# Sums of squares and roots of a normalised projection: columns per token tile, or rows of 512 tokens

**Profiler page.** How to read it: one execution, slowest core, us unless ns; L and a number is a source line. 1 busy time by engine, 2 the same in 40 slices (tenths; PEclk the granted TensorE clock), 3 DMA queues, 4 the chain that set the end, 5 groups by cost and what they waited for, 6 DMA issues and landing times.

```text
span 1959.4 us, 40107 instructions
## 1 busy us (share of the span) xinstructions
PE 1907.1 (97%) x17761; PEld 1160.7 (59%) x17761; DVE 790.2 (40%) x1469; ACT 548.8 (28%) x1012; POOL 31.2 (2%) x48
## 2 busy tenths in 40 slices
PE   6999999999999999999999999999999999999997
PEld 4786467884778657888886353534444353534444
DVE  5853784967763477666564001001001101001003
ACT  3332653445542374555353000000100000000001
POOL 1000000000000000000000000000000000000000
PEclk8999999999999999999999999999999999999999
DMA  8314624426553394556779999999999999999993
GB/s 298 129 49 120 232 100 145 137 88 239 191 197 129 127 345 172 186 202 177 191 281 322 382 414 408 413 411 407 420 398 416 400 415 405 409 410 406 419 398 151
DMA packets 181378, 545.75 MB, mean 279 GB/s; under 512 B 6906, under 2 KB 43409, under 8 KB 164700
## 3 DMA queue, kind: packets, MB, share of 16 engines
q1 hardware_dynamic: 175776, 528.64, 70.8%
q0 software_dynamic: 3888, 12.35, 2.0%
q10 hardware_dynamic: 1548, 2.24, 0.3%
HBM read 538.35 MB, written 6.96 MB: 278 GB/s over the span
## 4 chain that ended last, share of the span: by engine, by line
PE 91%; DVE 4%; DMA 2%; ACT 2%; issue 1%; SPq 0%; DVEq 0%; PEldq 0%
PE bank L862 88%; PE bank L900 1%; DMA ring<-in_w_in 1%; DMA ring<-in_attn_w_qkv 1%; ACT ring_r L1867 1%; PE bank L1436 0%; DMA ring<-in_ff_w 0%; DVE nmax L2520 0%; PE bank L1666 0%; PE bank L988 0%; DVE ring_r L2477 0%; DVE scratch L2512 0%; DVE scratch L2514 0%; SPq L771 0%; DVE scratch L2513 0%
## 5 line engine op out<-in xcount | busy, mean ns | idle before, releaser
L862 PE MATMUL bank<-scratch,modrow 128*32 128x384 f32 (+1 forms) x3840 | 355.2, 529 | 1.0 <-PEq L1616 1.0
L862 PE MATMUL bank<-H_r,ring_r 128*128 128x256 f32 (+2 forms) x1296 | 303.7, 316 | 1.2 <-ACT H_r L1772 0.8
L862 PE MATMUL bank<-scratch_r,ring_r 128*128 128x256 f32 (+2 forms) x1280 | 278.6, 344 | 9.2 <-ACT scratch_r L2025 3.2
L862 PEld LDWEIGHTS bank<-scratch,modrow 128*32 128x32 f32 x3840 | 124.9, 110 | 224.1 <-issue 221.8
L862 PE MATMUL bank<-ring,scratch 128*32 128x256 f32 (+2 forms) x4176 | 244.9, 387 | 0.0
L862 PEld LDWEIGHTS bank<-scratch_r,ring_r 128*128 128x128 f32 (+1 forms) x1280 | 216.2, 195 | 41.5 <-issue 5.1
L862 PEld LDWEIGHTS bank<-H_r,ring_r 128*128 128x128 f32 (+1 forms) x1296 | 224.0, 190 | 19.4 <-issue 1.2
L862 PE MATMUL bank<-ring,modrow 128*32 128x512 f32 (+1 forms) x2304 | 232.8, 557 | 0.0
L3093 DVE TENSOR_TENSOR H<-H,bank 128x512 f32<-128x512 f32 (+1 forms) x48 | 29.8, 621 | 443.1 <-PE bank L862 441.2
L862 PEld LDWEIGHTS bank<-ring,scratch 128*32 128x32 f32 (+1 forms) x4176 | 135.6, 110 | 103.1 <-issue 16.8
L862 PE MATMUL bank<-H_r,scratch_r 128*128 128x512 f32 x544 | 194.6, 402 | 1.1 <-DVE H_r L2416 1.0
(11 more groups left out here) (297 smaller groups left out, 1620.5 us busy)
## 6 DMA issues: line engine op xcount, KB each, us to landing
ring<-in_moe_w SPq DMA_DIRECT2D x56, 2048.0 KB, 15.9
scratch<-in_moe_w SPq DMA_DIRECT2D x56, 1536.0 KB, 14.7
scratch<-in_moe_w SPq DMA_DIRECT2D x40, 2048.0 KB, 15.6
ring<-in_moe_w SPq DMA_DIRECT2D x40, 1536.0 KB, 14.4
ring<-in_ada_w SPq DMA_DIRECT2D x23, 2048.0 KB, 9.6
ring<-in_ff_w SPq DMA_DIRECT2D x14, 2048.0 KB, 8.5
ring<-in_w_mod SPq DMA_DIRECT2D x11, 2048.0 KB, 12.3
ring<-in_ff_w SPq DMA_DIRECT2D x8, 1792.0 KB, 8.3
```

What stands on the lines that cost most here:

```text
L862: m = nc.tensor.matmul(out_, w, x_, start=first, stop=last)
```

**Timings so far.**

| | before |
|---|---|
| median of 3 runs | 1963.44 us (1959.76 to 1964.18) |
| the profiled execution | 1961.68 us, its span 1959.4 us |
| TensorE (PE) busy | 1907.1 us, 97% |
| VectorE (DVE) busy | 790.2 us, 40% |
| ScalarE (ACT) busy | 548.8 us, 28% |
| chain that ended last | PE 91%, DVE 4%, DMA 2%, ACT 2%, issue 1% |

**Computes.**

```python
def rms_norm(x, g):
    xf = x.astype(jnp.float32)
    y = xf * lax.rsqrt(jnp.mean(xf * xf, axis=-1, keepdims=True) + EPS)
    return (y * g.astype(jnp.float32)).astype(x.dtype)

cq  = rms_norm(p[..., OFF_MLA_Q:OFF_MLA_Q + MLA_Q_RANK], q_norm)     # 256 features
ckv = rms_norm(pkv[..., L_MLA_KV:L_MLA_KR], kv_norm)                 # 128 features
q = rms_norm(p[..., OFF_GQA_Q:OFF_CONV].reshape(B, T, GQA_HEADS, GQA_HEAD_DIM), q_norm)        # 6 heads of 64
k = rms_norm(pkv[..., L_GQA_K:L_GQA_V].reshape(B, T, GQA_KV_HEADS, GQA_HEAD_DIM), k_norm)      # 2 heads of 64
```

**Modification.** The squares become the moving operand and a table of 32 columns the stationary one. Each product gives 32 output partitions, one strip of a bank, with all tokens along the free axis; the table column decides in which row of the strip the mean lands. Squares with a common strip add up in it. ScalarE and VectorE then work on rows of up to 512 tokens over all partitions, and the spread is a product of an identity column, broadcast, with the rows of roots. The sums of the convolution keep their old form. The sums of squares also wait for the landing of the table's rest, which the old form waited for one group later.

```diff
+T_SUM, T_ALL = 3184, 3280
+SUM_Q, SUM_KV, SUM_HEADS, SUM_HEADS_LOW = 0, 1, 63, 33
...
+    t[:, T_SUM], t[:, T_SUM + 32] = 1 / Q_RANK, 1 / P
+    t[:64, T_SUM + 63] = t[64:, T_SUM + 64] = 1 / GQA_D
...
+        ROW_SEED, ROW_HALF, ROW_ROOT = (view(4096 + TOK * i, TOK) for i in range(3))
...
+        def row_areas(l):
+            return [(slice(0, P), slice(0, TOK))] if l == 0 else [(slice(0, P), slice(0, LAT)), (slice(0, 64), slice(LAT, TOK))]
...
+            def rank_sums(l):
+                nq = queries(l)
+                strips = [[(SQ[2], TOK, SUM_KV), (SQ[4], nq, SUM_HEADS)], [(SQ[3], TOK, SUM_HEADS_LOW), (SQ[5], nq, SUM_HEADS)],
+                          [(SQ[0], nq, SUM_Q), (SQ[1], nq, SUM_Q)], [(SQ[6], nq, SUM_HEADS)]]
+                b, _ = start()
+                for step in range(2):
+                    for q, tiles in enumerate(strips):
+                        if step < len(tiles):
+                            sq, n, c = tiles[step]
+                            last = product(bank[b][32 * q:32 * q + 32, 0:n], tab[:, T_SUM + c:T_SUM + c + 32], sq[:, 0:n],
+                                           step == 0, step == len(tiles) - 1)
+                last.then_inc(bank_ready[b], 1)
+
+            def spread_rows(l):
+                nq = queries(l)
+                counts["roots"] += 1
+                pe.wait_ge(root_ready, counts["roots"])
+                for row_, nb, n, used in ((64, 1, nq, P), (31, 1, TOK, 64), (62, 2, TOK, 64), (0, 2, nq, P), (32, 2, nq, P),
+                                          (96, 2, nq, P)):
+                    b, _ = start()
+                    m = P // nb
+                    for h in range(nb):
+                        last = nc.tensor.matmul(bank[b][m * h:m * h + m, 0:n],
+                                                ident[0:used, row_ + h:row_ + h + 1].broadcast_to([used, m]),
+                                                ROW_ROOT[0:used, 0:n], start=True, stop=True)
+                    last.then_inc(bank_ready[b], 1)
...
-                sums_of_squares(layer_specs(l))
+                pe.wait_ge(table_rest_landed, 16)
+                rank_sums(l)
                 half_columns("in.g0", [tile(P, nq)] * 2)
...
-                spread_roots(layer_specs(l))
+                spread_rows(l)
...
-                seed(spec_columns(layer_specs(l))[1])
+                b, n = t.next()
+                act.wait_ge(bank_ready[b], n + 1)
+                for rows_, columns_ in row_areas(l):
+                    last = nc.scalar.activation(ROW_SEED[rows_, columns_], bank[b][rows_, columns_], ACT.Abs_reciprocal_sqrt,
+                                                bias=tab[rows_, T_EPS:T_EPS + 1])
+                last.then_inc(seed_ready, 1)
...
-                roots(spec_columns(layer_specs(l))[1])
+                b, n = ready()
+                counts["roots"] += 1
+                dve.wait_ge(seed_ready, counts["roots"])
+                for rows_, columns_ in row_areas(l):
+                    y, p_ = ROW_SEED[rows_, columns_], ROW_HALF[rows_, columns_]
+                    last = v.scalar_tensor_tensor(p_, y, -0.5, y, ALU.mult, ALU.mult)
+                link(last)
+                for rows_, columns_ in row_areas(l):
+                    p_ = ROW_HALF[rows_, columns_]
+                    last = v.scalar_tensor_tensor(p_, bank[b][rows_, columns_], EPS, p_, ALU.add, ALU.mult)
+                last.then_inc(bank_taken[b], 1)
+                written(b, n)
+                for rows_, columns_ in row_areas(l):
+                    last = v.scalar_tensor_tensor(ROW_ROOT[rows_, columns_], ROW_HALF[rows_, columns_], 1.5,
+                                                  ROW_SEED[rows_, columns_], ALU.add, ALU.mult)
+                last.then_inc(root_ready, 1)
```

More of the change, by code:

```diff
@@ L85 @@
 T_COS, T_SIN, T_COS32, T_SIN32 = 448, 704, 960, 1216
-T_DFT, T_DFTC, T_DFTS, T_IOTA, T_UPPER, T_GATHER, T_ALL = 1472, 1728, 2240, 2752, 3040, 3168, 3184
+T_DFT, T_DFTC, T_DFTS, T_IOTA, T_UPPER, T_GATHER, T_SUM, T_ALL = 1472, 1728, 2240, 2752, 3040, 3168, 3184, 3280
+SUM_Q, SUM_KV, SUM_HEADS, SUM_HEADS_LOW = 0, 1, 63, 33
 FIRST_PARTS = (1, 0)
@@ L137, in constant_table @@
         t[:, T_SEL + j] = i % 32 == j
-    t[:, T_GATHER:T_ALL] = i[:, None] % 32 == np.arange(T_ALL - T_GATHER)
+    t[:, T_GATHER:T_SUM] = i[:, None] % 32 == np.arange(T_SUM - T_GATHER)
     t[:, T_PART] = i % EXPERTS
@@ L252, in sem @@
             return ctx.enter_context(nc.semaphore(name))
-        S_SCRATCH = 21384
+        S_SCRATCH = 21328
         with ExitStack() as under:
@@ L270, in build @@
         cond = sb("cond", [P, 2, KT, 34])
-        root = sb("root", [P, 4, 48])
+        root = sb("root", [P, 4, 32])
         scale_col = sb("scale_col", [P, KT, 2])
@@ L2057, in _ @@
                 square(2, k, x)
-            nc.scalar.activation(root[:, 1, 47:48], tab[:, T_EPS:T_EPS + 1], ACT.Abs_reciprocal_sqrt)
+            nc.scalar.activation(root[:, 1, 31:32], tab[:, T_EPS:T_EPS + 1], ACT.Abs_reciprocal_sqrt)
             take(ACT.Copy, modrow[:, 0, :], bank[fill_turn[0]][:, :], *fill_turn)
```

**Predicted.** The prediction took TensorE to bound the kernel where the change acts. Its terms, -5.3 - 2.7 + 0.9 + 0.6 = -6.5 us with some given back at later waits, led to 1957.5 us, range 1953.5 to 1961 us.

**Outcome.** The changed kernel takes 1950.94 us, the median of 4 runs (1947.11 to 1953.49), beside 1963.81 us for the kernel before (4 runs, 1959.76 to 1969.04).

The account below looks back on a forecast made before the run.

Parts of the forecast that it names:

- That TensorE bounds the stretch, so that what leaves its stream leaves the time: Where the change acts, TensorE runs with hardly a gap; nearly every microsecond leaving its stream leaves the time.
- The sums, forecast to shrink by 5.3 and 2.7 us: Layers 0 and 1: 56 and 36 short instructions become 14 a layer in strips, taking 1.8 and 1.4 us.
- The spread, forecast to grow by 0.9 and 0.6 us: Full-width instructions replace short ones: 5.5 us against 4.6 in layer 0, 3.7 against 3.1 in layer 1.
- The longer computation of the roots, expected to fit in VectorE's idle time: VectorE's roots take perhaps 1.5 to 2 us more, fitting in its idle time before the convolution's mean.
- the sum of 6.5 us: Net saving over both layers: -5.3 - 2.7 + 0.9 + 0.6 = -6.5 us.
- given back at later waits: Some of the 6.5 us saving expected to be lost at later waits, leaving 1957.5 us.
- The way to the other side: Strips and 64-wide halves not side by side: sums 6.6 us, split spreads +3.7 us, kernel near 1967 us; slower 0.05.

Follow-up runs that it names:

- the second set: Changed kernel without edit, timed again beside the kernel before: 1950.23 us (4 runs) against 1966.98 us (20 runs), ratio 0.9913.

**Why the kernel got faster, and by more than twice what was forecast.**

**The main cause.** The old sums of squares were products with one or two moving columns, and they cost twice: their own time on TensorE, and a granted clock that fell from 2.4 to 1.2 GHz while they ran or right behind them. The new ones take 1.85 and 1.41 us in the two layers in place of 7.01 and 3.94 us, and the clock stays at 1.00. In one pair of traces the shorter sums are worth 7.7 us, and what stands behind them, the gate half and the convolution's sum, is worth 3.6 us (15.08 to 12.75 us in layer 0, and 8.18 to 7.27 us in layer 1, where a new 0.39 us wait is in the latter). Of the 7.7 us some 0.8 us are the clock's too: most of the 56 old instructions in layer 0 start 0.112 us apart and the last nine about 0.2 us, and at 0.112 us all 56 would take 6.25 us, an estimate from this trace. So the products' own time is worth 6.9 us and the clock 4.4 us; the spread, the products that copy the roots back over the partitions, gives back 2.2 us and the wait 0.4 us. In a second execution of the old kernel the sums of layer 0 took 9.81 us and the stretch behind them 15.55 us, so the clock alone cost 3.6 + 2.8 us in that layer.

**That TensorE bounds the stretch, so that what leaves its stream leaves the time: right.** Nothing but a 0.39 us wait for the roots in layer 1 came in its place. The changed kernel's traced execution came to the first sums 1.35 us late, was 7.5 us ahead behind the spread of layer 1, and its whole span was 8.2 us shorter.

**The sums, forecast to shrink by 5.3 and 2.7 us: right.** They shrank by 5.2 and 2.5 us. Seven products in strips of 32 output partitions, 14 instructions of 512 columns, take 1.92 us, while 4 full-width ones of that length take 1.88 us: 0.137 against 0.47 us each, 3.4 times as fast with uneven strips. The Trainium skill, "TensorEngine Tiling (Array Packing)", section "Theoretical Speedup", gives up to 4 times for dimensions up to 32; the trace agrees.

**The spread, forecast to grow by 0.9 and 0.6 us: the right sign, too small.** It grew by 1.1 and 1.05 us. The two 64-wide halves do run side by side at 512 columns (12 instructions in 2.8 us, 0.23 us each). What exceeded the reckoning in layer 0 were above all the products whose stationary operand has only 64 rows: at full width two of them start 0.53 us apart, two with 128 rows 0.43 us, and 0.1 us more passes where the first kind follows the second.

**The longer computation of the roots, expected to fit in VectorE's idle time: right in layer 0, at the limit in layer 1.** Three operations of 0.69 us replaced three of 0.20 us and ended 6.8 us before the spread began. In layer 1 six operations, 2.3 us together, ended just at the spread: 0.39 us of wait in one trace and none in another. In the trace with the wait VectorE was busy with convolution taps and a weight split until 4.9 us after the sums, so the wait is not the roots' length alone.

**The step that failed: the removed products were priced at their own time alone, 5.3 and 2.7 us, and of the sum of 6.5 us some was expected to be given back at later waits.** What they did to the products behind them was put at nothing: the granted clock was taken to be the same with and without the change. The clock was worth 4.4 us in the first pair of traces and 8.2 us in the mean over 20 and 4 runs. The rows to see it were in the profile of the old kernel: the same 24 gate products took 8.08 us directly behind the sums and 5.74 us behind the spread, and a window of 3.7 us behind the sums had a clock of 0.50. No more than the 0.39 us wait was given back; the missing term made the gain larger. Without it the change would have been worth some 4.3 us, an estimate from the first pair of traces, less than the forecast sum, and the kernel would have ended inside the stated range.

**The way to the other side, strips and halves that do not run side by side, did not come about.** Its price was also added up wrongly: 0.6 us less for the sums and 0.9 + 3.7 us more for the spread in layer 0, with about as much in layer 1, comes to some 1971 us and not to 1967 us.

**How it was shown.** A second profile of the old kernel had the fall again, in both layers. With the old column products added to the changed kernel, the clock fell again to 0.50 in both layers and the kernel took 15.2 us more, for products worth some 10.2 us at full clock; its clock was short by 4.9 us more. With the same number of products on the same stationary tiles, but 128 moving columns instead of one or two, the clock stayed at 1.00 in both layers, though weights loaded for 6.28 of 6.40 us; the products took 6.42 and 4.18 us and nothing behind them was slower. So neither the changes of the stationary tile nor the full-precision products bring the clock down here: it fell with one or two moving columns and stayed with 128. The whole kernel's time does not show this difference. Beside the old kernel the run with the column products has a ratio of 0.9995, the run with the 128-column ones 0.9992, and one with as long a run of 512-column products 1.0005, whose intervals overlap; the first two were not timed in one set. It is the granted clocks that tell them apart. The mean clocks of whole executions go the same way: the part of the span that the clock was short of averages 23.3 and 21.6 us in two sets of the old kernel (20 and 13 runs), 15.6 and 15.1 us in two sets of the changed one, 20.0 us with the column products added, 14.9 us with the 128-column ones and 16.1 us with the 512-column ones. Most of this lies outside the two layers' norms, in both kernels alike.

TensorE was busy all through the sums in the windows, weight loads for 7.00 of 7.00 us, when the clock began to fall. The Trainium skill, "TensorE: Matmul & The Clock Gate", section "What's actually happening", says that a hardware block sets the clock by how busy the array has been of late. By the rule in its section "Why this matters for your kernels", to leave no long idle gaps between products, the clock should have stayed up here, as TensorE had none; the traces show it at 0.50 all the same, and the measurement decides. What TensorE did before the clock fell was busy time by the profile, with one or two moving columns to each weight load.

**The sum again.** At full clock the change is worth 6.9 - 2.2 - 0.4 = 4.3 us; the clock was short by 8.2 us less in the set with 20 runs of the old kernel. Together 12.5 us, beside 12.9 us measured in the first set and 16.8 us in the second, whose interval (14 to 20 us) begins above that sum. What makes up the other 4 us of the second set is open. The mean clock does not account for them, and the same old kernel moves that way from set to set: its span, less the part that the clock was short of, averages 1940.8 us in this set and 1938.3 us in a later one. Open are also some 4 us by which the changed kernel with added wide products was slower than its trace and clock account for. Not settled either is when mixed-in wide products protect the clock: with the old column products in four bursts between gate products the old kernel was 9.1 us faster (ratio 0.9954, 0.9937 to 0.997), the clock held in layer 0, but fell to 0.52 to 0.56 for 11 us in layer 1; of the 9.1 us the mean clock accounts for 4.1 us, and the rest is open.

**What to carry to other kernels.**

Before pricing a group of TensorE products that is to go, look at the granted clock in and behind it and at the mean time of identical products directly behind it and elsewhere: a run of products with one or two moving columns can cost more behind it than its own row says. Where a reduction over partitions can be turned so that the data move and a narrow table stands still, four strips of 32 output partitions run side by side. Where the sums must stay columns, a trial with wide products put between them is cheap; it removed the fall in one layer here and not in the other, in the one trace taken.

**What the runs showed of the hardware that was not expected.**

- The granted clock fell to 0.50 while TensorE was busy without a gap: in or behind 56 instructions with one or two moving columns (7.15 us) and behind 36 of them (4.08 us), each with a 128x128 weight load. With 128 moving columns 56 instructions took 6.42 us and the clock stayed at 1.00. At full clock both kinds start 0.11 us apart, so the further columns cost nothing here.
- The place and length of the fall vary between executions of one kernel: in layer 0 the column products of the old kernel took 7.15 us in one and 9.95 us in another. With it the total varies; 20 runs of the old kernel lay between 1961.31 and 1972.42 us with clocks from 0.984 to 0.991.
- At full output width and full clock, 512-column instructions with 64 stationary rows start 0.53 us apart, those with 128 rows 0.43 us.
